# Two transformer-like blocks on one core: rope angles moved, latents without their first norm, own weight slots for two output jobs, matmuls from the next job in the last recurrent head

**Profiler page.** How to read it: one execution, slowest core, us unless ns; L and a number is a source line. 1 busy time by engine, 2 the same in 40 slices (tenths; PEclk the granted TensorE clock), 3 DMA queues, 4 the chain that set the end, 5 groups by cost and what they waited for, 6 DMA issues and landing times.

```text
span 1812.3 us, 28865 instructions
## 1 busy us (share of the span) xinstructions
PE 1656.3 (91%) x10394; PEld 1342.3 (74%) x10394; DVE 853.3 (47%) x1462; ACT 745.4 (41%) x1150; POOL 651.1 (36%) x375
## 2 busy tenths in 40 slices
PE   3998978868799998999999998999998999999997
PEld 3786667755476667878888887788886878888885
DVE  4618877655875552642121225566663452211125
ACT  1332333322575443623232336767673632323232
POOL 4345320002442114544444444232323544444441
PEclk9899999998899999999999998899999999999998
DMA  9522210001221122233333331122221232333331
GB/s 304 160 84 70 70 47 3 3 2 53 58 58 41 35 59 82 59 93 93 94 94 102 93 107 56 47 70 69 69 69 55 69 99 82 105 93 93 94 103 59
DMA packets 250941, 140.33 MB, mean 77 GB/s; under 512 B 10105, under 2 KB 242640, under 8 KB 250848
## 3 DMA queue, kind: packets, MB, share of 16 engines
q1 hardware_dynamic: 249008, 135.02, 25.6%
q10 hardware_dynamic: 832, 2.36, 0.3%
q0 software_dynamic: 1008, 1.66, 0.3%
HBM read 136.93 MB, written 2.10 MB: 77 GB/s over the span
## 4 chain that ended last, share of the span: by engine, by line
issue 54%; PE 17%; POOL 13%; DVE 7%; ACT 3%; DVEq 2%; DMA 2%; POOLq 1%; ACTq 0%; SPq 0%
POOL w_low L558 12%; PE bank L726 8%; PE bank L1016 2%; DVE bank L1974 2%; DMA w_ada_piece<-in_w_ada 1%; DVEq L2416 1%; PE bank L1176 1%; PE bank L1203 1%; PE bank L1175 1%; DVE tmp L1974 1%; DVE v_centred L1974 1%; PE bank L1158 1%; DVE sum_sq L1974 1%; POOL w_low_z L573 0%; DMA w_raw<-in_mlp_w 0%
## 5 line engine op out<-in xcount | busy, mean ns | idle before, releaser
L558 POOL TENSOR_TENSOR w_low<-w_raw,w_high 128x1024 fp32r<-128x1024 f32 (+2 forms) x222 | 525.9, 2370 | 1032.6 <-ACT w_high L1443 1032.3
L726 PE MATMUL bank<-act_high,w_high 128*128 128x512 f32 x992 | 397.2, 400 | 12.9 <-POOL w_low L558 10.2
L726 PE MATMUL bank<-act_high,w_low 128*128 128x512 f32 x992 | 388.1, 391 | 0.0
L726 PE MATMUL bank<-act_low,w_high 128*128 128x512 f32 x992 | 388.0, 391 | 0.0
L1443 ACT ACTIVATE w_high<-w_raw 128x1024 fp32r<-128x1024 f32 (+2 forms) x222 | 223.5, 1007 | 276.1 <-PE bank L726 255.2
L726 PEld LDWEIGHTS bank<-act_high,w_high 128*128 128x128 f32 x992 | 186.6, 188 | 67.2 <-POOL w_low L558 14.4
L726 PEld LDWEIGHTS bank<-act_high,w_low 128*128 128x128 f32 x992 | 186.6, 188 | 40.6
L726 PEld LDWEIGHTS bank<-act_low,w_high 128*128 128x128 f32 x992 | 186.7, 188 | 39.5 <-issue 2.4
L726 PE MATMUL bank<-hid_high,w_high 128*128 128x512 f32 x488 | 190.5, 390 | 4.2 <-DVE mix_out L2640 4.1
L726 PE MATMUL bank<-hid_low,w_high 128*128 128x512 f32 x488 | 190.0, 389 | 0.0
L726 PE MATMUL bank<-hid_high,w_low 128*128 128x512 f32 x488 | 189.9, 389 | 0.0
(11 more groups left out here) (538 smaller groups left out, 2827.3 us busy)
## 6 DMA issues: line engine op xcount, KB each, us to landing
w_raw<-in_mlp_w SPq DMA_DIRECT2D x128, 512.0 KB, 4.0
w_raw<-in_hgrn_w_in SPq DMA_DIRECT2D x32, 512.0 KB, 4.0
w_raw<-in_w_in SPq DMA_DIRECT2D x29, 512.0 KB, 3.9
w_ada_piece<-in_w_ada SPq DMA_DIRECT2D x6, 2048.0 KB, 13.5
w_raw<-in_w_out SPq DMA_DIRECT2D x8, 512.0 KB, 3.9
w_raw<-in_mla_w_o SPq DMA_DIRECT2D x8, 512.0 KB, 4.0
w_raw<-in_hgrn_w_o SPq DMA_DIRECT2D x8, 512.0 KB, 3.9
w_raw<-in_mla_w_in SPq DMA_DIRECT2D x6, 512.0 KB, 3.9
```

What stands on the lines that cost most here:

```text
L558: gp.tensor_tensor(WL[:, c0 % 2, 0:kt, 0:m], WR[:, c0 % 2, 0:kt, 0:m], WH[:, c0 % 2, 0:kt, 0:m].bitcast(F32), ALU.subtract).then_inc(w_lo, 1)
L726: mm = pe.matmul(bank[0:m, :], w[:, s, k, 0:m], a[:, k0 + k, :], start=(k == 0 and w is WH and a is hi), stop=(k == kt - 1 and w is WL))
```

**Old kernel.**

| | before |
|---|---|
| timed runs, median (lowest to highest) | 1822.78 us (1819.93 to 1822.82) |
| profiled execution, its own time / its span | 1813.98 / 1812.3 us |
| TensorE matmuls busy | 1656.3 us, 91% |
| VectorE / ScalarE / GpSimd busy | 853.3 / 745.4 / 651.1 us |
| mean granted TensorE clock | 0.969 of full |
| back-to-back matmuls of 128x512, start to start, at full clock | 0.23 us |
| one load of a table of functions on ScalarE | 1.28 us |
| TensorE's wait for the first low half of the latents' input (act_low) | 7.9 us |
| VectorE's ten operations on the rope angles, between 455.6 and 462.4 us | 6.8 us |
| its residual operations (L2359), three of them | 2.64 us |

**Computes.**

```python
def rms_norm(x, g):
    return x * rsqrt(mean(x * x) + EPS) * g          # EPS = 1e-6
...
x = _layer_norm(ALPHA * x + gate * o, ln_g, ln_b, LN_EPS)   # end of the first block
...
a = rms_norm(h, norm_gains[layer, 0])
# layer 0: latent attention
proj = a @ w_in                                      # 1024 -> 512 + 256 + 64
c_q, c_kv, k_r = split(proj)
q  = rms_norm(c_q, q_norm) @ w_uq                    # 8 heads, 128 + 64 (rope)
kv = rms_norm(c_kv, kv_norm) @ w_ukv
k_rope = apply_rope(k_r, cos, sin)
m = softmax(causal(scores)) @ v @ w_o
# layer 1: the recurrence, 8 heads
o = rms_norm(o, o_norm) * silu(g_x)
m = o @ w_o
...
h = h + rms_norm(m, norm_gains[layer, 1])
h = h + rms_norm(sq_relu_mlp(rms_norm(h, norm_gains[layer, 2]), w1, w2), norm_gains[layer, 3])
```

**Modification.**

- The rope angles are computed by VectorE between the latents instead of between the output jobs, both sines are taken after them, and the eight residual operations that stood between the latents move into the attention heads (two after each odd head).
- The square of the mean in the LayerNorm is made by ScalarE instead of two VectorE operations. The first tile of the norm's gained output and its low half are made by VectorE instead of ScalarE and GpSimd.
- The latents are copied raw out of PSUM; the factor R1 of the norm before them cancels in their own norms, and only its epsilon is carried into their sums of squares. R1 and R3 are made together, with one pair of table loads.
- The jobs V0+2, V0+3, W0+2 and W0+3 get slots of their own for both halves of the weights, and these are made during the last head.
- In the last recurrent head three input tiles of job W0+1 (nine matmuls) run before the wait for the last head's output, and the Ln table is loaded early.

```diff
@@ -169 +169 @@
         ANGK = at("angle_k", 201, [P, T], I32)
-        PIX = at("positions_sb", 141, [P, T], I32)
+        PIX = at("positions_sb", 195, [P, T], I32)
         CMASK = at("causal_mask", 203, [P, P])
@@ -271 +271 @@
         OUTB = [PB[6], PB[7], PB[0], PB[1]]
+        SPARE = {c0 + 2 + n: (at(f"w_high_s{c0}_{n}", kb + 8 * n, [P, 8, P], F32R),
+                              at(f"w_low_s{c0}_{n}", kb + 8 * n + 4, [P, 8, P], F32R))
+                 for c0, kb in ((V0, 88), (W0, 40)) for n in range(2)}
@@ -560 +564 @@
-                for k in range(KT):
+                gp.wait_ge(act_lo, KT * USE[use] + 1)
+                for k in range(1, KT):
                     gp.wait_ge(gained, KT * norm + k + 1)
@@ -666 +671 @@
-                with gp.Fori(0, KT // 2 - 1) as i:
-                    for s in range(2):
-                        low(c0 + s, i * 2)
+                low(c0)
+                low(c0 + 1)
+                low_spare(c0 + 2)
+                low_spare(c0 + 3)
+                low(c0 + 4)
+                low(c0 + 5)
                         low(c0 + s, i * 2)
+            def low_spare(c):
+                wh, wl = SPARE[c]
+                gp.wait_ge(w_hi, c + 1)
+                gp.tensor_tensor(wl[:, :, :], WR[:, c % 2, :, :], wh[:, :, :].bitcast(F32), ALU.subtract)\
+                    .then_inc(w_lo, 1)
@@ -712 +727 @@
         def _(pe):
-            def job(c0, r, fr, n, kt=8, m=P, hi=AH, lo=AL, k0=0, token_major=False, ready=None, bank=None):
+            def job(c0, r, fr, n, kt=8, m=P, hi=AH, lo=AL, k0=0, ready=None, bank=None,
+                    spare=None):
                 bank = bank or PB[s]
+                wh, wl = spare or (WH[:, s], WL[:, s])
                 pe.wait_ge(w_lo, c0 + 1 + r)
                 pe.wait_ge(fr, n)
-                if not token_major:
-                    for k in range(kt):
-                        if ready is not None:
-                            pe.wait_ge(ready[0], ready[1] + k + 1)
-                        for w, a in ((WH, hi), (WH, lo), (WL, hi)):
-                            mm = pe.matmul(bank[0:m, :], w[:, s, k, 0:m], a[:, k0 + k, :],
-                                           start=(k == 0 and w is WH and a is hi), stop=(k == kt - 1 and w is WL))
-                else:
-                    for t in range(TT):
-                        for k in range(kt):
-                            for w, a in ((WH, hi), (WH, lo), (WL, hi)):
-                                mm = pe.matmul(PB[s][:, t * P:(t + 1) * P], a[:, k0 + k, t * P:(t + 1) * P],
-                                               w[:, s, k, :], start=(k == 0 and w is WH and a is hi),
-                                               stop=(k == kt - 1 and w is WL))
+                for k in range(kt):
+                    if ready is not None:
+                        pe.wait_ge(ready[0], ready[1] + k + 1)
+                    for n_, (w, a) in enumerate(((wh, hi), (wh, lo), (wl, hi))):
+                        mm = pe.matmul(bank[0:m, :], w[:, k, 0:m], a[:, k0 + k, :],
+                                       start=(k == 0 and n_ == 0), stop=(k == kt - 1 and n_ == 2))
                 mm.then_inc(job_done, 1)
@@ -1262 +1271 @@
                 for k in range(2, WHOLE):
-                    job(c0 + k, 0, fr, f0 + k + 1, hi=hi, lo=lo)
+                    job(c0 + k, 0, fr, f0 + k + 1, hi=hi, lo=lo, spare=SPARE.get(c0 + k))
@@ -1398 +1407 @@
             hgrn(None, HEADS - 1)
+            part(W0 + 1, (free["go"], 2), "hgrn_o", 4, KT - 1, HH, HL)
             part(W0, (free["go"], 1), "hgrn_o", KT - 1, KT, HH, HL)
-            part(W0 + 1, (free["go"], 2), "hgrn_o", 4, KT, HH, HL)
+            part(W0 + 1, (free["go"], 2), "hgrn_o", KT - 1, KT, HH, HL)
             whole_jobs(W0, free["go"], 0, HH, HL)
@@ -1598 +1608 @@
             high(O0 + 7)
-            act.wait_ge(rp_ang, 1)
-            act.activation(SIN[:, :], ANG[:, :], ACT.Sin).then_inc(rp_sin, 1)
             square_centred(4)
@@ -1607 +1615 @@
             square_centred(KT - 1)
+            act.wait_ge(ln_pe, 2)
+            act.activation(R1[:, :], PB[3][:, :], ACT.Square, scale=1.0 / D).then_inc(ln_act, 1)
             act.wait_ge(ln_dve, 3)
@@ -1637 +1647 @@
                                    bias=BLN[:, k:k + 1]).then_inc(act_hi, 1)
-                    act.activation(LNSQ[:, k, :], M[:, k, :], ACT.Identity, scale=GLN[:, k:k + 1],
-                                   bias=BLN[:, k:k + 1]).then_inc(gained, 1)
+                    if k:
+                        act.activation(LNSQ[:, k, :], M[:, k, :], ACT.Identity, scale=GLN[:, k:k + 1],
+                                       bias=BLN[:, k:k + 1]).then_inc(gained, 1)
                 for k in range(KT):
@@ -1646 +1657 @@
             high(I0 + 2)
-            rstd_of(D, R1, 2)
+            norms[0] += 1
@@ -1662 +1673 @@
             square_latent(2)
-            rstd_of(KVL * P, R3, 3)
+            norms[0] += 1
+            act.wait_ge(nm_pe, norms[0])
+            act.activation(R3[:, :], PB[3][:, :], ACT.Ln, scale=1.0 / (KVL * P))
+            act.activation(R1[:, :], PB[2][:, :], ACT.Ln, scale=1.0 / D, bias=CST[:, 3:4])
+            act.drain()
+            act.activation(R3[:, :], R3[:, :], ACT.Exp, scale=-0.5).then_inc(nm_dev, 1)
+            act.activation(R1[:, :], R1[:, :], ACT.Exp, scale=-0.5).then_inc(nm_dev, 1)
             high(I0 + 5)
@@ -1671 +1688 @@
             high(I0 + 6)
-            act.wait_ge(rp_ang, 2)
-            act.activation(COS[:, :], ANG[:, :], ACT.Sin).then_inc(rp_sin, 1)
             square_latent(4)
             high(H0)
+            act.wait_ge(rp_ang, 1)
+            act.activation(SIN[:, :], ANG[:, :], ACT.Sin).then_inc(rp_sin, 1)
+            act.activation(COS[:, :], COS[:, :], ACT.Sin).then_inc(rp_sin, 1)
             square_latent(5)
@@ -1693 +1711 @@
             act.wait_ge(nm_pe, norms[0])
-            act.activation(RQ, PB[2][:, 0:TT], ACT.Sqrt, scale=1.0 / (QL * P), bias=CST[:, 3:4]).then_inc(nm_dev, 1)
+            act.activation(RQ, PB[2][:, 0:TT], ACT.Sqrt, scale=1.0 / (QL * P)).then_inc(nm_dev, 1)
             act.sem_inc(h_q, 1)
             values_copied(1)
+            def high_spare(c):
+                act.wait_ge(w_loaded[c % 2], loads(c) * 16)
+                act.activation(SPARE[c][0][:, :, :], WR[:, c % 2, :, :], ACT.Copy).then_inc(w_hi, 1)
@@ -1728 +1751 @@
                     exponentials(3)
+                if n is None:
+                    high_spare(V0 + 2)
                 if n is not None:
@@ -1748 +1773 @@
                     turned(3)
+                if n is None:
+                    high_spare(V0 + 3)
                 if o is not None:
@@ -1803 +1830 @@
                         high(c0 + 1)
-                    if 0 < k < WHOLE - 1:
+                    if c0 + 2 in SPARE:
+                        if k == WHOLE - 3:
+                            high(c0 + WHOLE - 1)
+                    elif 0 < k < WHOLE - 1:
                         high(c0 + 1 + k)
@@ -1927 +1957 @@
                     high(G0 + 4, n * 4)
+                if n is None:
+                    act.activation(SMALL[:, 44:45], CST[:, 3:4], ACT.Ln)
                 if o is not None:
@@ -1934 +1966 @@
                     act.activation(GG[:, :], TG[3][:, :], ACT.Silu).then_inc(g_gate, 1)
+                if n is None:
+                    act.wait_ge(job_done, W0)
+                    high_spare(W0 + 2)
                 if n is not None:
@@ -1950 +1985 @@
             hgrn(None, HEADS - 1)
+            high_spare(W0 + 3)
             boundary(2, W0, (1, 2))
@@ -2298 +2334 @@
                 centred(XH[:, k, :])
-            dve.wait_ge(pos_loaded, 48)
-            dve.tensor_copy(ANG[:, :], PIX[:, :])
-            dve.drain()
-            dve.tensor_scalar(ANG[:, :], ANG[:, :], FC[:, 0:1], None, MUL)
-            dve.drain()
-            dve.tensor_scalar(ANGK[:, :], ANG[:, :], float(1 / (2 * np.pi)), None, MUL)
-            dve.drain()
-            dve.tensor_copy(SIN[:, :], ANGK[:, :])
-            dve.drain()
-            hi1 = 6.28125
-            hi2 = float(np.float32(2 * np.pi - hi1))
-            hi2 = float(np.frombuffer((np.frombuffer(np.float32(hi2).tobytes(), np.uint32) & np.uint32(0xFFFFF000))
-                                      .tobytes(), np.float32)[0])
-            for part in (hi1, hi2, float(2 * np.pi - hi1 - hi2)):
-                stt(ANG[:, :], SIN[:, :], -part, ANG[:, :], MUL, ADD)
-                dve.drain()
-            dve.tensor_scalar(ANG[:, :], ANG[:, :], -3.1415925, 3.1415925, ALU.max, ALU.min)
-            after(rp_ang)
             out_tile(4)
@@ -2338 +2356 @@
-            dve.tensor_scalar(R1[:, :], PB[3][:, :], 1.0 / D, None, MUL)
-            dve.drain()
-            stt(R1[:, :], PB[3][:, :], 1.0 / D, R1[:, :], MUL, MUL)
-            dve.drain()
+            dve.wait_ge(ln_act, 1)
             dve.wait_ge(ln_pe, 3)
             dve.drain()
-            dve.wait_ge(ln_act, 1)
```

(66 more changed lines are left out.)

**Estimate beforehand.** TensorE, 91% busy, was taken to bound the kernel nearly everywhere, so gains come only from its waits. 5.7 + 1 + 4.3 + 3.4 + 2 - 1.5 = 14.9 us, so 1808 us; range 1801 to 1816.

**After the run.** Change in run time: -0.28%.

The changed kernel took 1812.8 us (median of 18 runs, 1809.05 to 1819.25). The kernel before, timed beside it, had a median of 1819.49 us over 18 runs. The ratio is 0.9972 with a 95% interval of 0.9961 to 0.9984, so about 5 us faster (0.28% of 1819.49), in an interval of 2.9 to 7.1 us; the two medians themselves lie 6.7 us apart. Two runs of before that took 4130 and 5648 us are no part of the ratio.

The account below looks back on a forecast made before the run.

Parts of the forecast that it names:

- End of the first block: Output jobs to LayerNorm's sums: 3.5 us of angle waits, 1.5 us of rstd_a operations, 0.70 us of ScalarE's tile; 5.7 us gained.
- Raw latents: At the latents: they start earlier by about the wait for rstd_a, but TensorE idles little there; 1 us gained.
- The angles hold the rotated key: Rotated key held by 6.8 us of angles; with residual operations on softmax, whole gain lost, 1822 us; same 0.08, slower 0.04.
- Residual operations in the heads: Attention heads: eight residual operations share VectorE with the softmax, and weight copies enter ScalarE's last heads; 1.5 us lost.
- Own slots for the attention's output jobs: Third output job of attention: own slots, filled in the last head, remove all of the 4.26 us weight wait.
- Last recurrent head: Wait of 5.59 us for hid_low: nine matmuls fill 2.1 us, early table load saves 1.3 us; 3.4 us gained.
- Clock: At attention's output and the last recurrent head: shorter waits should spare about 2 us of lowered TensorE clock.

**Why the prediction was wrong: most gains came, and the moved work took much of them back.**

The prediction said 1808 us, 14.9 us less than the 1822.78 us of before and in a range of 1801 to 1816. The kernel took 1812.8 us, inside the range, but it is only about 5 us faster (ratio 0.9972, 0.9961 to 0.9984), a third of the gain that was forecast. The main cause: the change moved VectorE's rope angles to a place where work that TensorE needs stands behind them (the squares of the sixth latent, and the weights of the second value job). There, from the column sum to the first query jobs, TensorE lost 5.5 us, and the forecast's sum had nothing for it. That is about all that the angles had earned: 4.6 us at the output jobs and 1.2 us up to the rotated key's job. With the angles back between the output jobs and the residual operations back between the latents the loss was gone and the kernel took 1809.42 us, ratio 0.9951 (0.9935 to 0.9967) against 0.9972; by the order of matmuls it was 2.6 us ahead, the 5.5 us and 2.9 us in the attention heads less the 4.6 and 1.2. With the residual operations alone left out the 5.5 us stayed lost, so they are the angles' doing. Two smaller misses add to it: the residual operations cost 3.0 us and not 1.5, and the last recurrent head gave 1.0 us of 3.4.

Step by step:

- **End of the first block, 5.7 us expected.** Right, and if anything low. The waits of 1.46 and 2.75 us went to 0 and 0.25, and the square of the mean left the chain. The lead over before grew by 7.1 us up to the first matmul of the latents.

- **Raw latents, 1 us expected.** Missed: the lead changed by -0.3 us there. TensorE's half-clock stretches there add up to 10.2 us both before (from 478.0 and from 488.2 us) and after (from 483.6 us), but after the change 1.8 us more was lost to them behind the first matmul of the latents, and 1.8 us less ahead of it. That hides the gain of this step, and it is why the step before looks low. A wait of 0.84 us before the rotated key's job is new as well; it was 0.56 us with the angles and the residual operations back.

- **The angles hold the rotated key: the rival that was named, at 6.8 us, and given no place in the sum.** This is the step that failed. The prediction counted only what the angles cost where they stood, 4.2 us of waits, and nothing for where they went. (The 6.8 us are those of eight operations, not ten; four more, for the cosine, follow them.) They went between the fourth latent and the sixth, and two things that TensorE needs stand behind them: the squares of the sixth latent, and, over ScalarE, which waits for the angles before the sines, the weights of the second value job. ScalarE stood 5.74 us. Two of the angle operations ran under a subtraction of GpSimd and took 1.34 and 2.74 us, where the same operations take 0.49 and 0.69 alone; that put the end of the angles up to 2.9 us later (an estimate from these four numbers). TensorE then waited 0.48 us before the column sum and 2.16 us before the second value job, and its granted clock, 1.00 over that stretch before, fell during the second wait: half speed (1.2 of 2.4 GHz) for 6.8 of 10 us, a mean of 0.66. By the order of matmuls the 5.5 us are 0.6 at the first wait, 2.4 at the second and 2.4 at half speed behind it; the first 1.6 us of the half speed fell into idle time and cost nothing. The rotated key itself, which the rival named, was not what TensorE waited for. The Trainium skill ("TensorE: Matmul & The Clock Gate", section "Part 1: The HAM clock gate") calls K, the share of the clock that is passed, "binary", 4/8 or 8/8, and gives 1.2 GHz for the first; the trace agrees, its means of 0.66 and 0.70 are mixtures of stretches at 1.0 and 0.5.

- **It takes both exits to mend.** Two things held TensorE behind the angles. With ScalarE's weight copy put ahead of its wait for the angles, the value job's weights came in time and the kernel did not get faster (1814.19 us): TensorE waited 2.48 us for the sixth latent's squares instead. Taking the angles away from there, with the residual operations back in their place, removed the loss, wait and half clock together.

- **Residual operations in the heads, 1.5 us expected.** Mis-sized by half: without them, and with nothing else changed, the waits for the probabilities (2.1 us in all) vanished and TensorE was 3.0 us ahead. The eight operations took 8.4 us in the trace, so some 5.4 us of them did fit into idle time. The last pair cost most, 1.3 us: its first operation took 2.71 us beside a subtraction of GpSimd, where one that nothing held took 0.53, and the longest single wait for the probabilities, 1.2 us, is behind it, in the last head.

- **Own slots for the attention's output jobs, 4.3 us expected.** Right. The wait of 4.26 us became 0.22, and with it went a half-clock stretch behind it that had cost 1.7 us. Over this place the lead grew by 4.35 us net of the last residual pair, and by 5.7 us in the kernel without residuals.

- **Last recurrent head, 3.4 us expected: 1.0 us came.** The nine matmuls did fill 2.1 us. But the table load was worth nothing, as the next section's rows show: it had already run during the wait for the sum of squares. And the spare weights, made early on ScalarE, started a GpSimd subtraction of 2.35 us, which held VectorE's operation on hid_low, the very last one of the chain: 2.42 us where it had been 0.69. The terms close: 5.59 - 2.1 + 1.73 + 0.12 for the small extra operation of ScalarE is 5.34 us, and the trace has 5.40. With the copies put behind the head, hid_low took 0.69 us and the wait was 3.62.

- **Clock, 2 us expected over both places.** 1.7 us came at the attention's output jobs, where the wait went. At the last recurrent head the wait stayed and so did 6.8 us at half speed. A new half-clock stretch at the value jobs took 2.4 us. In all three places the clock fell during or behind a wait of 2 us and more. In four kernels with a wait of 2.2 to 2.5 us at the value jobs it fell every time, for 3.4 to 6.8 us, and in the one with the angles back, without that wait, it stayed at 1.00. But such a wait does not bring it every time. In the kernel before, TensorE idled 2.17 us further on, in the MLP behind the recurrent layer, and kept its full clock (timeline, and busy time and clock, before):

```profile
1489.01 0.50 PE L726 MATMUL bank<-hid_high,w_high 128*128 128x512 f32 x1 [2.17 <-DVE mix_out L2640]
...
1485.00:1490.00 5.00, 2.83 (x13) 2.04 (x12) 4.01 (x6) 1.06 (x1) 1.99 (x2) 1.00 0.37 105
1490.00:1495.00 5.00, 5.00 (x23) 4.13 (x22) 0.10 (x1) 0.21 (x1) 0.39 (x1) 1.00 0.35 105
```

In the changed kernel a wait of 1.90 us at the same place had half clock behind it. So a wait can be priced with and without the clock, but which of the two comes is not known ahead from its length.

- **The base.** The forecast was counted from 1822.78 us, a median of three runs. With 18 runs the median of before is 1819.49. So 3.3 us of the way from 1822.78 to 1812.8 are no gain of the change, and the time looks nearer to the forecast than the gain is: that it lies in the range is in part luck.

**What the runs showed of the hardware.**

**A subtraction of GpSimd holds VectorE operations whose float inputs all lie in SBUF.** In the trace after, hid_low<-hg_out,hid_high took 2.42 us under a subtraction of GpSimd and 0.69 us in the kernel without that overlap; sum_sq<-sum_sq,mix_out took 2.70 us at the median in 6 cases that began under one, and 0.69 in the 17 others; in the kernel with ScalarE's weight copy ahead of its wait for the angles, a tensor_scalar of one SBUF tile (an angle operation) took 2.46 instead of 0.43. Not every overlap does it: in six earlier recurrent heads the operation on hid_low and GpSimd's subtraction began within 0.02 us of each other, and there it was GpSimd's that became longer, 2.9 us instead of 2.4, while hid_low took 0.69. An operation with one input in PSUM is not held: mix_out<-bank,mix_out never took more than 0.69 us, under GpSimd or not. The Trainium skill ("GPSIMD Engine Reference", section "Specifications") says that GpSimd's SBUF interfaces are shared with VectorE and that there is contention with VectorE instructions in a 2-port mode or with two SBUF inputs; the trace agrees for two SBUF inputs, and the sizes are these: the held operation ended 0.5 us (hid_low) and 0.3 us (the angle operation) after GpSimd's own.

**In these traces a table load does not wait for its function's input.** ScalarE's rows around the sum of squares in the last recurrent head, before:

```profile
1371.18 0.59 ACT L1916 ACTIVATE hg_out_sq<-bank 128x512 f32<-128x512 f32 x1
1371.86 1.28 ACT L1932 ACT_TABLE_LOAD   x1
1373.15 0.69 ACT L1932 ACTIVATE hg_out_dev<-bank,consts 128x512 f32<-128x512 f32 x1
```

and after, with the small extra operation that was to load the table early:

```profile
1368.89 0.59 ACT L1946 ACTIVATE hg_out_sq<-bank 128x512 f32<-128x512 f32 x1
1369.57 1.28 ACT L1961 ACT_TABLE_LOAD   x1
1370.87 0.20 ACT L1961 ACTIVATE small<-consts 128x1 f32<-128x1 f32 x1
1370.98 0.67 ACT L1964 ACTIVATE hg_out_dev<-bank,consts 128x512 f32<-128x512 f32 x1
```

In both the load begins 0.1 us after the square ends and does not wait for the sum of squares, which TensorE began at 1371.96 us in the first. From the square's start to the logarithm's start it is 1.97 us before and 2.09 after: the early load cost 0.12 us.

**What to carry to other kernels.**

Work that is moved off a busy engine's path has to be priced where it lands as well: list what stands behind it in that engine's order, follow each item to TensorE, and do the same for every other engine that waits for it. Two exits can hide behind one another, so mending the wait that the trace names may only show the next. A weight copy that is started earlier also starts GpSimd earlier, and that can lengthen a VectorE operation of two SBUF inputs from 0.7 to 2.4 us, so look first at what VectorE does in those 2.4 us.
